# Constant products in TensorE's waits at the norms, and slab rests moved ahead in the feed-forward stages

**Profile.** How to read it: one execution, slowest core, us unless ns; L and a number is a source line. 1 busy time by engine, 2 the same in 40 slices (tenths; PEclk the granted TensorE clock), 3 DMA queues, 4 the chain that set the end, 5 groups by cost and what they waited for, 6 DMA issues and landing times. The chain is left out here.

```text
span 2164.6 us, 28984 instructions
## 1 busy us (share of the span) xinstructions
PE 2070.7 (96%) x12096; PEld 1769.0 (82%) x12096; DVE 1360.0 (63%) x2086; ACT 754.0 (35%) x941; POOL 149.8 (7%) x129
## 2 busy tenths in 40 slices
PE   7999999999999899999999999899999989998997
PEld 7979978878887787777878887788888879678997
DVE  5955965776774557646876774555555455565555
ACT  4464465221222434435221222522122242554332
POOL 0500500000002000030000002000000200020001
PEclk9999999999999899999999999899999999998999
DMA  6743644554543210222554543333442333123552
GB/s 230 237 148 127 236 158 152 187 190 165 192 157 118 91 42 6 103 97 83 188 188 166 193 154 118 117 134 110 165 146 86 118 147 137 40 79 130 174 175 87
DMA packets 69227, 301.32 MB, mean 139 GB/s; under 512 B 6128, under 2 KB 24176, under 8 KB 49136
## 3 DMA queue, kind: packets, MB, share of 16 engines
q1 hardware_dynamic: 66384, 290.06, 38.6%
q10 hardware_dynamic: 2720, 9.51, 1.2%
HBM read 298.50 MB, written 1.05 MB: 138 GB/s over the span
## 5 line engine op out<-in xcount | busy, mean ns | idle before, releaser
L383 PE MATMUL PS<-xh,wh 128*128 128x512 f32 (+1 forms) x3772 | 1034.0, 349 | 9.6 <-DVE wh L344 4.8
L383 PEld LDWEIGHTS PS<-xh,wh 128*128 128x128 f32 x3772 | 680.8, 189 | 103.2 <-DVE wh L344 5.1
L383 PE MATMUL PS<-xl,wh 128*128 128x512 f32 (+1 forms) x2134 | 727.4, 341 | 0.0
L340 ACT ACTIVATE wh<-raw 128x2048 fp32r<-128x2048 f32 (+3 forms) x226 | 386.8, 1712 | 313.7 <-PE PS L383 230.0
L344 DVE TENSOR_TENSOR wh<-raw,wh 128x2048 fp32r<-128x2048 f32 (+3 forms) x188 | 388.1, 2065 | 141.4 <-ACT wh L340 141.0
L383 PEld LDWEIGHTS PS<-xl,wh 128*128 128x128 f32 x2134 | 405.4, 190 | 44.6
L383 PE MATMUL PS<-HH,wh 128*128 128x512 f32 (+1 forms) x1408 | 397.4, 367 | 6.9 <-DVE wh L344 6.7
L383 PEld LDWEIGHTS PS<-HH,wh 128*128 128x128 f32 x1408 | 252.8, 188 | 56.6 <-DVE wh L344 9.2
L842 DVE CUSTOM_DVE_ANT_0 NRM<-SQ,CBR 128x1024 f32<-128x1024 f32 x240 | 284.0, 1221 | 6.1 <-DVE mod L842 0.5
L383 PE MATMUL PS<-HL,wh 128*128 128x512 f32 (+1 forms) x704 | 258.0, 366 | 0.0
L786 ACT ACTIVATE SI<-PS 128x512 f32<-128x512 f32 (+1 forms) x88 | 48.1, 547 | 602.3 <-PE PS L383 577.6
(11 more groups left out here) (358 smaller groups left out, 1943.2 us busy)
## 6 DMA issues: line engine op xcount, KB each, us to landing
raw<-ffi_dram SPq DMA_DIRECT2D x88, 1024.0 KB, 5.0
SQ<-adat_dram SPq DMA_DIRECT2D x120, 512.0 KB, 3.7
raw<-ffo_dram SPq DMA_DIRECT2D x64, 704.0 KB, 4.2
raw<-layer_dram SPq DMA_DIRECT2D x36, 1024.0 KB, 5.0
lent<-layer_dram SPq DMA_DIRECT2D x14, 1024.0 KB, 7.5
raw<-odd_dram SPq DMA_DIRECT2D x12, 1024.0 KB, 4.8
raw<-even_dram SPq DMA_DIRECT2D x9, 1024.0 KB, 4.9
raw<-eout_dram SPq DMA_DIRECT2D x4, 1024.0 KB, 4.8
```

The lines of the kernel that those rows point to most:

```text
L340: act.activation(high(i)[:, 0:n], raw[:, i.slot, 0:n], ACT.Copy).then_inc(hi_done, 1)
L383: m = pe.matmul(out, w[rows, o:o + P], x, start=n == 0 and j == 0, stop=n == len(tiles) - 1 and j == 2)
```

**Old kernel.**

| what | before |
|---|---|
| span of the profiled execution | 2164.6 us |
| TensorE busy | 2070.7 us, 96% |
| VectorE busy | 1360.0 us, 63% |
| ScalarE busy | 754.0 us, 35% |
| mean granted TensorE clock | 0.978 |
| granted clock at 172 to 176 and 176 to 180 us (norm of layer 1) | 0.61, 0.54 |
| granted clock at 708 to 712, 712 to 716, 716 to 720, 720 to 724 us (first wide norm) | 0.59, 0.50, 0.50, 0.70 |
| TensorE's waits for DVE wh, line 344: 340 to 372 us, 372 to 700 us, 1050 to 1500 us | 1.9 us (1), 3.4 us (2), 3.4 us (2) |
| TensorE's waits for the norm's sums (DVE NRM, line 736), whole span | 10.4 us (6) |
| column sums for the conditions, line 842 | 240 of 1221 ns |

**Task.**

```python
def layer_norm(x):
    xf = x.astype(jnp.float32)
    mu = jnp.mean(xf, axis=-1, keepdims=True)
    var = jnp.mean(jnp.square(xf - mu), axis=-1, keepdims=True)
    return ((xf - mu) * lax.rsqrt(var + EPS)).astype(x.dtype)
def modulate(x, shift, scale):
    return x * (1.0 + scale) + shift
def post_norm(x, y):
    return layer_norm(ALPHA * x + y)
def swiglu(h, w_in, w_out):                 # D_FF = 2816
    gate, up = jnp.split(h @ w_in, 2, axis=-1)
    return (jax.nn.silu(gate) * up) @ w_out
```

**Patch.**

`fill` is new: products of constants on TensorE, written into a PSUM bank whose next user starts it anew. Fills stand in `pe_sums` ahead of the wait for the sums and behind the row products, and in the two RMS norms of block 1. In the feed-forward stages: the first stage works its pair of slabs off one after the other instead of interleaved; the rest of the down loop's second slab is taken in the last hidden step, ahead of that step's `chunk_sums`; and in the last stage (`HALVED`) the third slab is split in two halves, with TensorE starting on the first, and the scaling of X is done in two parts, in two steps.

```diff
+        HALVED = FIRSTS[5:]
+
+        def halved_hi(act, i):
+
+            act.wait_ge(slab_full[i.slot], 16 * (i.turn + 1))
+            act.wait_ge(slab_used, i.base - 1)
+            half = SIZE[i.base] // 2
+            act.activation(high(i)[:, 0:half], raw[:, i.slot, 0:half], ACT.Copy).then_inc(on["halved_hi"], 1)
+            act.activation(high(i)[:, half:2 * half], raw[:, i.slot, half:2 * half], ACT.Copy).then_inc(hi_done, 1)
+
+        def halved_lo(dve, i):
+
+            half = SIZE[i.base] // 2
+            dve.wait_ge(on["halved_hi"], 1)
+            dve.tensor_tensor(low(i)[:, 0:half], raw[:, i.slot, 0:half], high(i)[:, 0:half].bitcast(F32), ALU.subtract)\
+                .then_inc(on["halved_lo"], 1)
+            dve.wait_ge(hi_done, HI[i.base] + 1)
+            dve.tensor_tensor(low(i)[:, half:2 * half], raw[:, i.slot, half:2 * half], high(i)[:, half:2 * half].bitcast(F32),
+                              ALU.subtract).then_inc(lo_done["dve"], 1)
+
+        def dense_halved(pe, i, n):
+
+            pe.wait_ge(on["halved_lo"], 1)
+            pe.wait_ge(drained[i.par], i.d // 2)
+            for c in range(2):
+                if c:
+                    wait_split(pe, i)
+                m = product(pe, PS[:, 2 * i.par + c, 0:n], i, [((c * KT + k) * P, xh[:, k, 0:n], xl[:, k, 0:n]) for k in range(KT)])
+            m.then_inc(slab_used, 1)
...
             slab_begin(pe, i)
-            order = [(0, 0), (0, 1), (0, 2), (1, 0), (0, 3), (1, 1), (0, 4), (1, 2), (0, 5), (0, 6), (1, 3), (0, 7)]
-            for s, k in order + [(1, k) for k in range(4, KT)]:
+            if i.base == FIRSTS[0]:
+                order = [(s, k) for s in range(2) for k in range(KT)]
+            else:
+                order = [(0, 0), (0, 1), (0, 2), (1, 0), (0, 3), (1, 1), (0, 4), (1, 2), (0, 5), (0, 6), (1, 3), (0, 7)]
+                order += [(1, k) for k in range(4, KT)]
+            for s, k in order:
...
-        def act_scale(act, m):
+        def act_scale(act, m, parts=(slice(0, KT),)):
 
             act.wait_ge(on["xm_lo"], KT * (m + 1))
-            act.activation(X[:, :, 0:WIDTH[m]], X[:, :, 0:WIDTH[m]], ACT.Copy, scale=ALPHA).then_inc(on["x_scaled"], 1)
+            for part in parts:
+                mm = act.activation(X[:, part, 0:WIDTH[m]], X[:, part, 0:WIDTH[m]], ACT.Copy, scale=ALPHA)
+            if part.stop == KT:
+                mm.then_inc(on["x_scaled"], 1)
...
+        def fill(pe, bank_, src, n):
+
+            for _ in range(n):
+                pe.matmul(PS[:, bank_, 0:256], src[:, 0:P], src[:, 0:256], start=True, stop=True)
+
         def pe_sums(pe, m):
 
 
             n = WIDTH[m]
+            if m < 5:
+                nxt = Idx(FIRSTS[m + 1])
+                pe.wait_ge(drained[nxt.par], nxt.d // 2)
+                fill(pe, 2 * nxt.par, const, 3 if n > T else 4)
             for j in range(2):
                 pe.wait_ge(on["ln_all"], 2 * m + j + 1)
...
                 mm.then_inc(on["row_out"], 1)
+            if m < 5:
+                fill(pe, 2 * nxt.par, const, 6 if n > T else 3)
...
-                    if i.base in FIRSTS:
+                    if i.base in HALVED:
+                        halved_hi(act, i + 2)
+                    elif i.base in FIRSTS:
                         act_ahead(act, i)
-                    if i.base - 2 in FIRSTS:
+                    if i.base - 2 in HALVED:
+                        act_scale(act, m, (slice(0, KT // 2),))
+                    elif i.base - 3 in HALVED:
+                        act_scale(act, m, (slice(KT // 2, KT),))
+                    elif i.base - 2 in FIRSTS:
                         if m == 2:
                             conditions(act, 1)
                         act_scale(act, m)
...
             for k in range(2, FH):
-                dense(pe, Idx(FIRSTS[m] + k), 2, KT, xh, xl, 0, n)
+                if FIRSTS[m] in HALVED and k == 2:
+                    dense_halved(pe, Idx(FIRSTS[m] + k), n)
+                else:
+                    dense(pe, Idx(FIRSTS[m] + k), 2, KT, xh, xl, 0, n)
...
-                    if i.base in FIRSTS:
+                    if i.base in HALVED:
+                        halved_lo(dve, i + 2)
+                    elif i.base in FIRSTS:
                         dve_ahead(dve, i)
+                    if k == FH - 1:
+                        dve_ahead(dve, i + 1)
                     chunk_sums(dve, i)
...
                 def down(i, k):
-                    dve_ahead(dve, i)
+                    if k:
+                        dve_ahead(dve, i)
...
             pool.memset(one[:, :], 1.0).then_inc(on["one_set"], 1)
+            pool.memset(b1["PT"][:, 0, 0, :], 0.0).then_inc(on["pt_zero"], 1)
...
                     else:
+                        if n < DEPTH and j == 1:
+                            fill(pe, 2, const, 2)
                         pe.wait_ge(on["sq_ready"], 4 * n + 4)
...
             def block1(l):
+                if l == 0:
+                    pe.wait_ge(on["pt_zero"], 1)
+                    fill(pe, 2, b1["PT"][:, 0, 0, :], 10)
                 sum_squares(l)
+                fill(pe, 2, const if l else b1["PT"][:, 0, 0, :], 1)
                 root_rows(l)
+                fill(pe, 2, const, 3 if l else 4)
```

More of the change, by code:

```diff
@@ L506, in segments @@
             return SM3[u % 3][:, 0:SEGS[UNITS[u]] * w].rearrange("p (g k) -> p g k", k=w)[:, :, 0:n]
-        names = """xl_written mix_rest x_chunk v_done cz_zero tr_ready mod_cols late_in ctx_in kc_raw conv_done
+        names = """halved_hi halved_lo pt_zero xl_written mix_rest x_chunk v_done cz_zero tr_ready mod_cols late_in ctx_in kc_raw conv_done
                     sq_ready sq_folded one_set rstd_ready rms_rows first_hi first_lo half_lo rms_in rms_out xm_written perms_done roped blk_ready idx_scores_out idx_relu idx_used scores_out
```

**Estimate beforehand.** TensorE was taken to bound the kernel, leaving only its idle time and slow stretches to win. Slab part 10 plus clock part 6 made 16 us off 2168.8, so 2153 us, range 2147 to 2161.

**Effect.** Faster: a run takes 1.1% less time than it did.

The changed kernel took 2144.45 us (median of 4 runs, 2144.16 to 2145.72) against 2168.64 us: ratio 0.989, 95% interval 0.9878 to 0.9902. The profiled execution took 2144.41 us.

What follows compares the result with a forecast made beforehand.

Steps and rivals of the forecast that it cites:

- Slab waits: 10 of 11.5 us: Feed-forward stages: TensorE's 8 waits for a slab's low half total 11.5 us; the slab changes would win 10 of them.
- All three mechanisms: First pair's slab 2.9 us sooner against a 1.9 wait; second down slab 4.9 sooner against 3.4; halving takes about 2 off 1.73.
- The little that the prediction gave back for a late first residual: Ends of the hidden loops: column sums, now behind the slab's rest, delay the first residual; a little of the gain comes back.
- Products at seven norms: 9 us if the clock holds, 6 counted: Kernel start and norms: added products keep the clock up and remove slow matmuls, 9 us; 6 counted since the clock may drop.
- start: Kernel's first slab: 15 slow matmuls, 1.4 us to win.
- norm of layer 1: Layer 1's norm in block 1: slow matmuls costing about as much as the 1.4 us at the kernel's first slab.
- last norm ahead of a stage: After the last norm: 28 slow matmuls behind the wait at 1955.3 cost 2.6 us; those ahead of it cost nothing.
- the four wide norms: Only the slow sums and row products lie on the path there, about 1 us each.
- the second wait for xl: Four wide norms: slow matmuls end in a further 0.6 us wait for xl, which would hold a fast TensorE as well.
- The added products cost nothing: At the norms: products fit into waits of about 1.8 us ahead of the sums and 3.4 us behind the rows.
- the way to a slower kernel that was named: Slow-clocked products delay all seven norms by 1 to 2 us, new waits take the slab gain: about 2174 us; slower 0.02.

**Why the prediction was wrong.**

The direction was right and the size was not: 16 us were forecast, with at most 22 inside the range, and 24.2 came. The main cause of the measured outcome is the slab part: TensorE's waits for a slab's low half fell from 11.5 us in 8 places to 0.5 us in one, and with this part alone, without any added product, the kernel took 2151.36 us, 16.8 of the 24.2 us (13.2 by the ratio of the runs, with 8 to 18 as the interval). The added products alone gave 6.4 us (2161.75; 5.0 by the ratio).

1. "Slab waits: 10 of 11.5 us." This is the step that failed. All three mechanisms worked as described: the first pair's slab is ready before it is wanted, the rest ahead of the column sums removes four waits, and the halved slab removes the wait of 1.73. But the prediction took a wait to cost no more than its length. The same VectorE instructions in the two traces lie 12.4 us closer together at four places (2.2 at the first pair, 3.9 and 3.7 at the ends of the hidden loops of two stages, 2.6 in the last stage), where 11.0 us of waits went. The kernel before, at the third slab of the first feed-forward stage:

```profile
359.09 0.28 PE L417 MATMUL PS<-xh,wh 128*128 128x256 f32 x1
361.32 0.50 PE L383 MATMUL PS<-xh,wh 128*128 128x512 f32 x1 [1.95 <-DVE wh L344]
361.65 0.40 PE L383 MATMUL PS<-xl,wh 128*128 128x512 f32 x1
361.89 0.63 PE L383 MATMUL PS<-xh,wh 128*128 128x512 f32 x2
```

From 359.09 to 361.32 it is 2.23 us, where matmuls of 256 columns followed each other every 0.12 us, and the second matmul behind the wait comes after 0.33 us instead of 0.24. So a wait of 1.95 cost 2.2. The little that the prediction gave back for a late first residual never appeared. With 12.4 in place of 10 the forecast would still have come to about 2150 us, inside its range; what put the result outside is in the main the next point.
2. The same step missed a second price. On top of the products the slab part is worth 17.3 us (2161.75 to 2144.45), not 10 and not 12.4. With the products kept and the slab part undone, the granted clock fell from 1.00 to 0.5 right behind three of the eight slab waits, and TensorE did 8 matmuls in 3.4 us where it does 15 at full clock. When three products of constants were put into six of the waits, with the slabs no sooner there, the clock stayed at 1.00 at all three places, the median granted clock of the runs rose from 0.985 to 0.988, and the time fell from 2161.75 to 2158.22 us. So about 3.5 us of the 17.3 are clock; the two intervals touch, so the size is rough. It is a chance and no fixed price: in four traces with all eight waits idle, half clock followed 5 of 32. The profile of before had no such stretch behind its slab waits, so the rows that were read could not show it. The Trainium skill, "TensorE: Matmul & The Clock Gate", section "HAM oscillation — how this bites in real kernels", tells of a wait between two bursts of matmuls that has the next burst start cold. These traces agree in kind, with 353.0, 646.6 and 1964.1 us as the places; but the page's waits are for DMA and last some 3 to 5 us in every pass of a loop, while those here were for VectorE, lasted 1.7 to 2.1 us, and were followed by half clock only now and then.
3. "Products at seven norms: 9 us if the clock holds, 6 counted." By the traces these places gave 8.5 us, by the run with the products alone 6.4. The pieces of the 9 us were near: start 1.4 (forecast 1.4), norm of layer 1 1.9 (1.4), last norm ahead of a stage 2.8 (2.6), the four wide norms 2.4 together (about 4). Two of the wide norms lost 0.5 and 1.3 us: the low clock was not gone there, a stretch of it came later, into the pair of slabs (in the kernel after, 10 matmuls from 1732.5 to 1735.9 us at a granted clock of 0.50). The prediction also read the second wait for xl off the first wide norm and took it for all four. Before, it was 0.6, 1.3 and 0.9 us at the first three, but under 0.3 at the fourth, so nearly nothing hid the slow matmuls there.
4. "The added products cost nothing." Right at the norms of block 2: at the four wide ones they end 0.46 to 0.47 us ahead of the sums that TensorE waits for and 0.78 to 1.13 us ahead of xl. At the last norm ahead of a stage the second group runs at half clock, and the first matmul behind it starts at 1933.79 us without idle time, 0.16 us after the xl that it needs; before, with a wait there, that was 0.15. So the way to a slower kernel that was named, products that run slowly and put off all seven norms, did not occur.
5. The prediction had no term for low clock away from the norms. In the two profiled executions it came to +4.9 us in block 1 and -3.9 in the even mixer, a stage of block 2 that is not feed-forward. Neither can be counted on: with the products of block 1 alone the half-clock stretches of block 1 were back (2164.27 us, 3.9 us off), and with the waits filled the even mixer ran at full clock. Whether the products move the low clock about is open. The even mixer has both its half-clock stretches in the traces of four of the five kernels with products at the norms of block 2, and in none of the three without.

Put together: 12.4 us for the slab waits, 3.5 for the low clock behind them and 6.4 for the products are 22.3 of 24.2 us. The first of these is from two traces and the others are from medians, so the sum is an estimate. What makes up the other 2 stays open. The parts' runs spread by 4 to 11 us, and a profile shows one execution of each.

**What to carry to other kernels.**

Where TensorE is busy nearly all the time, count an idle wait of one to two microseconds above its length: add 0.2 to 0.3 us for its two edges, and a chance of half clock for the matmuls that follow (1.6 us each time at two places here). Removing the waits beats filling them (17.3 us for all eight against 3.5 for six filled), but constants in a wait that can't be removed cost nothing that could be seen here, as long as they end before the data comes. In a queue of a helper engine, put the small step that the bottleneck needs next ahead of bulk work that nobody waits for: one such move was worth 7.6 us by the traces and 10.2 by the medians, with no work saved.

**What the runs showed of the hardware.**

The time of one kernel moves with where the low clock falls. In one set of 23 runs the kernel before took 2160.9 us at a mean granted clock of 0.981 and 2171.5 at 0.976, with most of the runs over 2169 us at 0.974. In every trace the norms of block 2, but for the second wide one, have low clock at or near them; stretches elsewhere come, go and move: one near 129 us in one trace was at 101 us in another with the same work in block 1. So a stray stretch in one pair of traces is no effect of a change until more executions show it. The Trainium skill, "TensorE: Matmul & The Clock Gate", section "What's actually happening", says that the gate's window runs freely and doesn't start anew with a kernel; this spread agrees with it, though no run here controlled when a kernel starts against it. The changed kernel's four runs lay within 1.6 us, all at 0.989; whether it is steadier, or four runs are too few to tell, is open.
